# Loading the compression weights through the shared weight ring

**Profiler page.** One profiled execution on the slowest core, in us unless ns is written; L12 is line 12 of the kernel. 1 busy time (PEld: TensorE's weight loads), 2 busy tenths in 40 slices (PEclk: granted clock), 3 DMA queues, 4 the chain that ended last, 5 costly groups with the idle time before them and its releaser, 6 DMA issues.

```text
span 3443.3 us, 38561 instructions
## 1 busy us (share of the span) xinstructions
PE 3279.1 (95%) x15541; PEld 2663.2 (77%) x15541; DVE 1592.5 (46%) x1998; ACT 771.8 (22%) x1274; POOL 1272.8 (37%) x1270
## 2 busy tenths in 40 slices
PE   5999998998899999999999999989979999999998
PEld 4888886776778888888878888867658788888887
DVE  6633245887527443232365233568764432222223
ACT  2100013666212000000110000256751210000002
POOL 2433321333434444444424333222334344444442
PEclk7999999999999999999999999999999999999999
DMA  6433610000512221111133344000014111111111
GB/s 227 136 106 127 195 37 13 1 1 1 196 43 87 74 69 55 49 49 49 49 124 98 121 148 140 19 13 1 1 56 159 37 49 49 49 49 49 49 47 58
DMA packets 279194, 248.33 MB, mean 72 GB/s; under 512 B 9195, under 2 KB 261351, under 8 KB 278504
## 3 DMA queue, kind: packets, MB, share of 16 engines
q1 hardware_dynamic: 264178, 191.92, 18.7%
q10 hardware_dynamic: 14838, 53.94, 4.1%
HBM read 215.42 MB, written 30.41 MB: 71 GB/s over the span
## 4 chain that ended last, share of the span: by engine, by line
PE 88%; DVE 8%; ACT 2%; issue 1%; POOL 0%; ACTq 0%; POOLq 0%; DVEq 0%
PE lin L900 75%; PE aux L1091 2%; DVE pTL L1637 2%; PE pv L1105 2%; DVE negm L1631 1%; PE pv L1106 1%; PE lin L1067 1%; PE lin L1068 1%; PE pv L948 1%; PE lin L1046 1%; ACT pTH L1338 1%; PE aux L926 1%; DVE acc L708 1%; DVE tmp L1657 0%; PE lin L1070 0%
## 5 line engine op out<-in xcount | busy, mean ns | idle before, releaser
L873 POOL TENSOR_SCALAR whi<-wraw 128x512 fp32r<-128x512 f32 x476 | 378.8, 796 | 1620.2 <-PE lin L900 1594.2
L900 PE MATMUL lin<-hH,whi 128*128 128x512 f32 x2272 | 711.6, 394 | 15.4 <-DVE hL L519 12.6
L875 POOL TENSOR_TENSOR wlo<-wraw,whi 128x512 fp32r<-128x512 f32 x476 | 705.7, 1483 | 39.7
L900 PE MATMUL lin<-hL,whi 128*128 128x512 f32 x2272 | 703.6, 391 | 0.0
L900 PE MATMUL lin<-hH,wlo 128*128 128x512 f32 x2272 | 702.3, 390 | 0.0
L900 PEld LDWEIGHTS lin<-hH,whi 128*128 128x128 f32 x2272 | 425.3, 189 | 110.6 <-issue 25.6
L900 PEld LDWEIGHTS lin<-hL,whi 128*128 128x128 f32 x2272 | 428.8, 189 | 90.4
L900 PEld LDWEIGHTS lin<-hH,wlo 128*128 128x128 f32 x2272 | 428.2, 188 | 90.5
L1686 DVE SCALAR_TENSOR_TENSOR xT<-lin,adac,xT 128x1024 f32<-128x1024 f32 x144 | 184.9, 1284 | 566.9 <-PE lin L900 566.9
L853 POOL TENSOR_SCALAR prob<-prob,fac 128x640 f32<-128x640 f32 (+7 forms) x256 | 184.4, 720 | 465.8 <-DVE fac L1621 447.9
L1706 DVE TENSOR_TENSOR tmp<-tmp 128x1024 f32<-128x1024 f32 x64 | 138.5, 2164 | 440.0 <-ACT tmp L1384 439.8
(11 more groups left out here) (238 smaller groups left out, 3717.8 us busy)
## 6 DMA issues: line engine op xcount, KB each, us to landing
wraw<-in_w_ff SPq DMA_DIRECT2D x128, 512.0 KB, 3.9
wraw<-in_w_ada SPq DMA_DIRECT2D x80, 512.0 KB, 3.8
wraw<-in_w_in SPq DMA_DIRECT2D x78, 512.0 KB, 5.1
adar<-in_w_ada SPq DMA_DIRECT2D x16, 512.0 KB, 11.1
x_keep<-xT ACTq DMA_DIRECT2D x4, 2048.0 KB, 9.0
mix_keep<-tmp ACTq DMA_DIRECT2D x16, 512.0 KB, 3.6
gate_keep<-ropes ACTq DMA_DIRECT2D x16, 512.0 KB, 6.8
wraw<-in_w_o SPq DMA_DIRECT2D x16, 512.0 KB, 4.1
```

The source lines that it names most:

```text
L873: pool.tensor_scalar(high, raw, 1.0, 1.0, ALU.mult, ALU.mult).then_inc(w_hi, 1)
L875: pool.tensor_tensor(wlo[:, SLOT[n], hf], raw, high.bitcast(F32), ALU.subtract).then_inc(w_split, 1)
L900: mm = pe.matmul(lin[c % 2][:, hf], w, m(k)[:, hf], start=first, stop=last)
```

**Starting point.**

| what | value |
|---|---|
| time, median of 3 runs (lowest to highest) | 3445.81 us (3445.08 to 3447.23) |
| time of the profiled execution, and its span | 3445.08 us, 3443.3 us |
| busy share TensorE, VectorE, ScalarE, GpSimd | 95%, 46%, 22%, 37% |
| TensorE's share of the chain that ended last | 88% |
| SyncE's time to issue one 256 KB piece of cmp_k (median) | 666 ns |
| one compression on TensorE, as the chain shows it | 7.1 to 7.4 us (64 matmuls) |

**Reference program.**

```python
def compress_blocks(k, w1, w2, pe):
    nc = (S - CMP_L) // CMP_D + 1                 # 63 blocks of 32 tokens, stride 16
    idx = np.arange(nc)[:, None] * CMP_D + np.arange(CMP_L)[None, :]
    blocks = jnp.swapaxes(k[:, idx], 2, 3) + pe
    flat = blocks.reshape(B, nc, N_KV, CMP_L * HEAD_DIM)
    return jax.nn.silu(flat @ w1) @ w2            # w1: 2048 x 256
...
z = h @ w_in[l] + b_in[l]
(cb, cc, cu, q, kc, vc, k_s, v_s, k_w, v_w, nsa_g, merge_g) = jnp.split(z, split_at, axis=-1)
kcmp = compress_blocks(kc, ck_w1, ck_w2, ck_pe)
vcmp = compress_blocks(vc, cv_w1, cv_w2, cv_pe)
```

**Change tried.** The compression weights become tiles of the plan: the four tiles of cmp_k stand between q2 and q3, the four of cmp_v between q3 and ks. Each goes into the next slot of the ring, in two transfers of 64 partitions each. TensorE waits for each tile separately and reports each as used. The places of their own and the loads beside ga3 to q0 are gone.

```diff
@@ -100,7 +100,10 @@
         assert next(ada, None) is None
         for name, off in (("kc", O_KC), ("vc", O_VC), ("q0", O_Q), ("q1", O_Q + P), ("q2", O_Q + 2 * P)):
             dense("w_in", 0, off, [name])
-        for name, off in (("q3", O_Q + 3 * P), ("ks", O_KS), ("vs", O_VS), ("kw", O_KW), ("ns", O_NSA), ("vw", O_VW)):
+        tiles += [("cmp", layer, 0, t) for t in range(CMP_T)]
+        dense("w_in", 0, O_Q + 3 * P, ["q3"])
+        tiles += [("cmp", layer, 1, t) for t in range(CMP_T)]
+        for name, off in (("ks", O_KS), ("vs", O_VS), ("kw", O_KW), ("ns", O_NSA), ("vw", O_VW)):
             dense("w_in", 0, off, [name])
         for i in range(0, KC, 2):
             dense("w_up_attn", 0, P * i, [("ua", i), ("ua", i + 1)])
@@ -133,7 +136,7 @@
             _at += 1
     _s = _at % RAW
     _at += 1
-    _count[_s] += 16
+    _count[_s] += 32 if _t[0] == "cmp" else 16
     SLOT.append(_s)
     PREVIOUS.append(_last.get(_s))
     _last[_s] = _n
@@ -145,7 +148,6 @@
             TILE_OF[_t[1], _name] = _n
     else:
         TILE_OF[_t] = _n
-CMP_BESIDE = [("ga", i) for i in range(3, KC)] + ["kc", "vc", "q0"]
 ADA_STREAM = [n for n, t in enumerate(TILES) if t[0] == "ada"]
 FIRST_TILE = [TILE_OF[l, ("cc", 0)] for l in range(DEPTH)] + [len(TILES)]
 
@@ -280,12 +282,11 @@
              ("stM", [P, 2, SEQ], F32)],
             [("xin", [P, NT, D], F32), ("adar0", [P, KC, 2 * 512], F32)])
 
-        (qS, kwH, kwL, ksH, ksL), (_, cmp_k1, blk, w2, pe_rows, _, cmp_v1), (cvH, cvL), (mxH, mxL), (hidH, hidL), (nt, crow, _, acc, posr, posf, adar1), (_, rope, rf), (outb,) = region(
+        (qS, kwH, kwL, ksH, ksL), (_, blk, w2, pe_rows), (cvH, cvL), (mxH, mxL), (hidH, hidL), (nt, crow, _, acc, posr, posf, adar1), (_, rope, rf), (outb,) = region(
             "r_m", 2 * KC * SEQ,
             [("qS", [P, NH, SEQ], F32R)] + [(n, [P, NKV, SEQ], F32R) for n in ("kwH", "kwL", "ksH", "ksL")],
-            [("q_first", [P, NH // 2, SEQ], F32), ("cmp_k1", [P, CMP_T, LPT * CMP_H], F32),
-             ("blk", [P, CMP_L // 2, NKV * 64], F32), ("w2", [P, 2, 2, HD], F32), ("pe_rows", [CMP_L, 2 * P], F32),
-             ("below", [P, 2 * NKV * SEQ - 2048 - 512], F32), ("cmp_v1", [P, CMP_T, LPT * CMP_H], F32)],
+            [("qS_", [P, NH, SEQ], F32R), ("blk", [P, CMP_L // 2, NKV * 64], F32), ("w2", [P, 2, 2, HD], F32),
+             ("pe_rows", [CMP_L, 2 * P], F32)],
             [("cvH", [P, 4, SEQ], F32R), ("cvL", [P, 4, SEQ], F32R)],
             [("mxH", [P, KC, SEQ], F32R), ("mxL", [P, KC, SEQ], F32R)],
             [("hidH", [P, 2, FG, SEQ], F32R), ("hidL", [P, 2, FG, SEQ], F32R)],
@@ -368,7 +369,6 @@
         p_small, p_vec, p_act, p_tr, p_ev = sem("p_small"), sem("p_vec"), sem("p_act"), sem("p_tr"), sem("p_ev")
         p_sq, acc_made, p_col, rope_out = sem("p_sq"), sem("acc_made"), sem("p_col"), sem("rope_out")
         raw_in = [sem(f"raw_in{i}") for i in range(RAW)]
-        cmp_w_in = [sem(f"cmp_w{i}_in") for i in range(2)]
         ada_used, ada_mm = sem("ada_used"), sem("ada_mm")
         w_hi, w_split, cmp_used, lin_done = sem("w_hi"), sem("w_split"), sem("cmp_used"), sem("lin_done")
         lin_free = [sem(f"lin_free{i}") for i in range(2)]
@@ -416,6 +416,13 @@
 
             t, s = TILES[n], SLOT[n]
             layer = t[1]
+            if t[0] == "cmp":
+                src = a["cmp_v_w1" if t[2] else "cmp_k_w1"]
+                for lh in range(2):
+                    r0 = (lh * CMP_L // 2 + t[3] * LPT) * HD
+                    sp.dma_start(wraw[64 * lh:64 * lh + 64, s, :].rearrange("p (k n) -> p k n", k=LPT),
+                                 src[layer, r0:r0 + LPT * HD, :].rearrange("(k p) n -> p k n", p=HD)).then_inc(raw_in[s], 16)
+                return
             if t[0] == "ada":
                 src, row, c0, k = a["w_ada"], ADA_K * P * t[3], ADA_W * t[2], ADA_K
             else:
@@ -818,7 +825,7 @@
                         if TILES[o][0] == "split":
                             sp.wait_ge(lin_done, CHUNK[TILES[o][1], TILES[o][6][-1]] + 1)
                         else:
-                            sp.wait_ge(ada_used, KIND_NO[o] + 1)
+                            sp.wait_ge(dict(ada=ada_used, cmp=cmp_used)[TILES[o][0]], KIND_NO[o] + 1)
                     if n == TILE_OF[layer, ("ua", 4)]:
 
                         sp.wait_ge(t_done, END_GROUP[free]["no"] + 1)
@@ -826,19 +833,6 @@
 
                         sp.wait_ge(v_done, N_VGROUPS)
                     load_tile(sp, n)
-                    for j, name in enumerate(CMP_BESIDE):
-                        if n == TILE_OF[layer, name]:
-                            load_compression(sp, j // CMP_T, j % CMP_T)
-
-            def load_compression(sp, kv, t):
-
-                if kv == t == 0:
-                    sp.wait_ge(lin_done, CHUNK[layer, ("uc", KC - 1)] + 1)
-                for lh in range(2):
-                    r0 = (lh * CMP_L // 2 + t * LPT) * HD
-                    sp.dma_start((cmp_k1, cmp_v1)[kv][64 * lh:64 * lh + 64, t, :].rearrange("p (k n) -> p k n", k=LPT),
-                                 a[("cmp_k_w1", "cmp_v_w1")[kv]][layer, r0:r0 + LPT * HD, :].rearrange("(k p) n -> p k n", p=HD)
-                                 ).then_inc(cmp_w_in[kv], 16)
 
             def gpsimd(pool):
                 def attention():
@@ -939,15 +933,16 @@
                     pe.wait_ge(blk_made, kv + 1)
                     if kv:
                         pe.wait_ge(cmp_made, 2)
-                    pe.wait_ge(cmp_w_in[kv], 32 * CMP_T * (layer + 1))
                     for t in range(CMP_T):
+                        n = TILE_OF[("cmp", layer, kv, t)]
+                        pe.wait_ge(raw_in[SLOT[n]], IN_SLOT[n])
                         for i in range(LPT):
                             l = t * LPT + i
                             for hc in range(2):
                                 at = i * CMP_H + hc * P
-                                mm = pe.matmul(pv[:, hc, 0:2 * NC], (cmp_k1, cmp_v1)[kv][:, t, at:at + P], blk[:, l, 0:2 * NC],
+                                mm = pe.matmul(pv[:, hc, 0:2 * NC], wraw[:, SLOT[n], at:at + P], blk[:, l, 0:2 * NC],
                                                start=l == 0, stop=l == CMP_L // 2 - 1)
-                    mm.then_inc(cmp_used, 1)
+                        mm.then_inc(cmp_used, 1)
 
                 H = lambda k: hH[:, k, :]
                 L = lambda k: hL[:, k, :]
@@ -1245,7 +1240,7 @@
                     z(f"q{j}", 0, qbias[:, j:j + 1], SCALE)
 
                 def silu(kv):
-                    act.wait_ge(cmp_used, 2 * layer + kv + 1)
+                    act.wait_ge(cmp_used, CMP_T * (2 * layer + kv + 1))
                     act.activation(hsig[:, :, :], pv[:, :, 0:2 * NC], ACT.Sigmoid).then_inc(hid_sig, 1)
 
                 def rope_high(name):
```

**Predicted.** The prediction took TensorE to bound the kernel where the change acts; 4 us at the second compression plus 3.9 us at ks made 7.9 us per layer, 16 us in two, giving 3462 us, range 3455 to 3472.

**Outcome.** Slower: a run takes 0.72% more time than it did.

The changed kernel takes 3471.11 us (median of 4 runs, 3469.14 to 3475.29) where the kernel before takes 3446.52 us (3445.08 to 3447.74): 24.6 us more, a ratio of 1.0072 with a 95% interval of 1.0058 to 1.0086. Four further runs of the changed kernel took 3469.34 to 3473.04 us.

A forecast was written before the change was run, and what follows sets the result against it.

The forecast's parts named there:

- two waits: In each layer, TensorE waits on late loads: about 4 us at the second compression and 3.9 us at ks.
- the sum: Both late loads together: 4 + 3.9 = 7.9 us per layer, 16 us in two layers, passed on whole by TensorE's chain.
- TensorE bounds this stretch: From q2 on, the chain of waits is almost unbroken TensorE work, so every delay there reaches the end.
- Slack behind kw: No-loss case: cmp_v streams fast enough and slack on VectorE and ScalarE hides ks's shift; about 3447 us; within 0.2%: 0.04.
- cmp_k costs nothing: In the cmp_k compression, only the fourth tile waits for q1 and is needed 5 us in: no loss.
- The second compression: cmp_v's tiles queue on SyncE behind q3's, which waits for q2; compression ends 3 to 5.5 us later, estimated 4 us.
- The wait at ks: ks loads into q3's slot: 5.6 us load and split against 2.3 us gives 3.3 us, with handshakes and loads about 3.9.
- a lower clock: After the stalls, a lower granted clock for TensorE could add some time; no size given.

**Why the prediction was nearly right in its two waits and low in the sum.**

**The main cause.** The change puts two loads per layer behind a product that TensorE has just ended, where before they were made far ahead: cmp_v's tiles, queued on SyncE behind a load that waits for q2, and ks, which takes the slot of q3. TensorE, the engine that sets the end, waits 4.0 us for the first and 3.9 us for the second, in each layer, and then runs at a granted clock of 0.50 instead of 1.00 for some microseconds. With only cmp_k in the ring, where no load is late, the kernel took 3446.83 us, beside 3447.50 us of the kernel before; with only cmp_v in the ring, where ks alone is late, it took 3456.73 us; with both weights in the ring, the changed kernel, 3471.11 us. With matmuls that nobody reads put into the two waits, the changed kernel held the clock at 1.00 and took 3463.90 us: the loads' lateness makes up some 16 us of the loss, the low clock 7.2 us.

**Point by point.**

- That TensorE bounds this stretch and hands every delay on to the end was right: of 25.3 us more span, 23.9 us can be read off between q2 and the end of ks in the two layers. Slack behind kw, where the chain runs over VectorE and ScalarE, was the strongest way to no loss that the prediction named. It hid nothing: VectorE's part starts 13.1 us later than before (574.63 instead of 561.52 us), just as much as ks ends later (535.79 instead of 522.68 us).
- That cmp_k costs nothing, as only its fourth tile waits for a product and is needed late, was right (3446.83 us with it alone in the ring, beside 3447.50 us before).
- The second compression was forecast to end 4 us later, estimated at 3 to 5.5 us. It ended 6.1 us later in layer 0 and 4.9 us in layer 1. With matmuls put into the waits, so that the clock stayed at 1.00, it was 4.8 us in both: this is what the landing of cmp_v behind q3's tile costs. The estimate of 4 us was a little small. The tile whose landing TensorE waited for last was then the third in layer 0 and the fourth in layer 1; the prediction named the last of the eight issues and the landing time of a piece but did not work out from them when the last tile lands.
- The wait at ks was forecast at 3.9 us: 3.3 us from a load of 3.7 us and a split of 1.9 us against 2.3 us of other work, and 0.6 us allowed for handshakes and the loads behind it. It measured 3.9 us in both layers. In layer 0 the split began 3.9 us behind q3's end and ks 2.3 us later, 6.2 us in all.
- The step that failed is the clock. The prediction said that a lower clock "could add some" and put no number to it, so the sum came to 16 us. The changed kernel took 24.6 us more than before. With matmuls in the waits and all loads as they were, it took 3463.90 us, 16.4 us more than the kernel before that was run beside it (3447.50 us): the forecast of 16 us, reached only where the clock does not fall. That 16.4 is so near to 16 is in part luck, as the traces give 2 x (4.8 + 3.9) = 17.4 us for the two late loads. The low clock was worth 7.2 us, the difference of the two kernels' medians; 6.4 us of it show in the traces, most of them at ks (13.85 and 13.51 us instead of 11.17 and 11.13).
- The measured 3471.11 us lie inside the stated range of 3455 to 3472, but 0.9 us from its end, and the prediction does not say what its upper end is made of.

That the clock would fall could have been read from the trace before. There too it fell where TensorE stood waiting, at the start of the attention, to 0.66 over the 20 us from 580, with TensorE busy for 14.1 of them:

```profile
580.00:600.00 20.00, 14.08 (x52) 8.13 (x52) 12.46 (x28) 8.70 (x18) 3.21 (x4) 0.66 0.01 1
```

What one wait of 4 us costs inside unbroken work is not in that row, as several waits follow one another there.

**What stays open.** About 1.4 us of the loss arise between the first layer's ks and the second layer's q2, outside of the stretch that the change touches. Their cause is open; in the kernel with only cmp_k in the ring, as fast as before, the same part of the trace is 0.6 us longer than before, so some of it can be the spread between executions. The experiment that put cmp_v's first tile ahead of q3 was not understood in advance, and its reading, above all how the half clock and the landing of the tiles share the 19 us of layer 0, rests on one trace.

**What to carry to other kernels.**

A buffer that is given up because "the ring can carry it" must be judged by the slot that each later tile then inherits: for every load find what frees its slot and what stands ahead of it in the issue order, and compare the gap to its use with transfer plus split. Here four more tiles per layer (cmp_k) cost nothing where their slots came free early, and there were 7.9 us of waits per layer where two loads hung on a product just ended. For an engine whose clock falls when it waits, count a second term for each wait of about 4 us: here 1.5 to 2.7 us per wait at ks, but only 0.1 to 1.3 us at the second compression, where transfers paced the work behind the wait anyway.

**What the runs showed of the hardware.**

- A wait of TensorE of 3.9 to 4.0 us was enough for the granted clock to fall from 1.00 to 0.50, and matmuls that nobody reads, put into the wait, kept it at 1.00: ks took 11.17 us with it and 13.85 us without, with the DMA share at 1.20 either way. A shorter wait did it too: with the first tile of cmp_v ahead of q3 the clock was 0.57 in the 2 us from 494, in which TensorE was busy throughout, behind a wait of 2.45 us. An idle time of 0.7 us at the same place in the kernel before left it at 1.00.
- In the second layer of the kernel with only cmp_v in the ring, the same wait of 3.9 us cost ks 1.5 us instead of 2.6: the price of such a wait varies with where it falls.
- Loads of cmp_v, in pieces of 64 partitions with rows of 1 KB, moved at about 230 GB/s, those of w_in, with rows of 512 bytes over 128 partitions, at about 290 GB/s (windows from 496 and from 522 us after). The cause was not looked for.
